# A hybrid decoder layer on 8 cores: the output projection's and FFN2's last chunks by halves, other slots for FFN2's first chunks, and the mean over all squared tiles

### Which function is being tuned?

```python
h = modulate(rmsnorm(x, norm_ffn1), sh1, sc1)
x = x + 0.5 * g1 * swiglu(h, ffn1_w_in, ffn1_w_out)
h = modulate(rmsnorm(x, norm_mix), sh2, sc2)
u, q, k, v, g = jnp.split(h @ w_in_mix, IN_SPLITS, axis=-1)
...
x = x + g2 * (jnp.concatenate([s5_out, ret_out], axis=-1) @ w_out_mix)
h = modulate(rmsnorm(x, norm_ffn2), sh3, sc3)
x = x + 0.5 * g3 * swiglu(h, ffn2_w_in, ffn2_w_out)
y = modulate(rmsnorm(x, norm_final), shift, scale)
```

### What does the change do?

It has four parts.

1. `late_places` gets another order, so FFN2's chunks 0 to 4 take the slots late_eighth, raw1, more0, raw2, raw0 in place of raw2, raw0, raw1, more0, late_eighth (and chunks 10 to 14, 20 to 24, 30 to 32 likewise).
2. The output projection's last two chunks and FFN2's last two are worked half by half: first half of both, second half of the first, the first half's four transposes, second half of the last, the second half's transposes.
3. The mean's products take all eight squared tiles, four as soon as each half is squared. VectorE's two additions and the semaphore `sq2_ready` go; the scaling of all eight tiles is now one step ahead of the wait for the root.
4. In `read_rows` a root of a constant stands between the two copies, so that ScalarE's table for the root is loaded there; its result is read by nobody.

```diff
-        late_places = (2, 0, 1, 8, 7, 9, 3, 4, 5, 6)
+        late_places = (7, 1, 8, 2, 0, 9, 3, 4, 5, 6)
...
                 for b in range(2):
                     act.wait_ge(*((late_done, end - GLU) if b else (rows_done, j + 1)))
                     copy(res_rows[0:OS, 512 * b:512 * (b + 1)], tok[b][0:OS]).then_inc(rows_ready, 1)
+                    if b == 0:
+
+                        fn(rms[:, 0:1], eps_t[:], ACT.Sqrt)
...
                 dve.wait_ge(xo_sum_ready, 2 * j + 2)
-                modulated(gs, xo, sc, slice(0, 4), ALU.mult)
-                dve.wait_ge(xo_sq_ready, 2 * j + 2)
-                st.step(tt(nt_o[:, 0:4], nt_o[:, 0:4], nt_o[:, 4:8], ALU.add))
-                tt(nt_o[:, 0:2], nt_o[:, 0:2], nt_o[:, 2:4], ALU.add).then_inc(sq2_ready, 1)
-                modulated(gs, xo, sc, slice(4, DT), ALU.mult)
+                modulated(gs, xo, sc, slice(0, DT), ALU.mult)
...
+            def out_half(i, b):
+
                 pe.wait_ge(*((glu_ready, i + 1) if i < CT // 2 else (r_ready, 1)))
                 pe.wait_ge(out_hi, i + 1)
                 pe.wait_ge(out_lo, i + 1)
+                for s in range(2):
+                    at = D_MODEL * s + 512 * b
+                    for n, (part, w) in enumerate(((0, whi_out[i]), (1, whi_out[i]), (0, low(OUT + i)))):
+                        ins = mm(tok[b][0:OS], mix_hl[:, 2 * i + s, part], w[:, at:at + 512],
+                                 start=(i == 0 and s == 0 and n == 0), stop=(i == 3 and s == 1 and n == 2))
+                if b == 0 and i == 3:
+                    ins.then_inc(rows_done, 1)
+                if b == 1:
+                    ins.then_inc(late_done, 1)
...
+            def own_mean(j):
+
                 for b in range(2):
...
+                    pe.wait_ge(xo_sq_ready, 2 * j + b + 1)
+                    for t in range(4 * b, 4 * b + 4):
+                        ins = mm(pn0[:, 0:OS], prmv("mean"), nt_o[:, t], start=(t == 0), stop=(t == DT - 1))
+                ins.then_inc(ms2_ready, 1)
...
+            for i in range(2):
                 for b in range(2):
...
+                    out_half(i, b)
+            out_half(2, 0)
+            out_half(3, 0)
+            out_half(2, 1)
+            turn_rows(0, 0)
+            out_half(3, 1)
+            turn_rows(0, 1)
             own_mean(0)
...
+            pe.wait_ge(hid2_ready, HT)
+            late_chunk(FT + HT - 2, rows_of(HT - 2, 0), half2_done)
+            late_chunk(FT + HT - 1, rows_of(HT - 1, 0), rows_done)
+            late_chunk(FT + HT - 2, rows_of(HT - 2, 1), late_done)
+            turn_rows(1, 0)
+            late_chunk(FT + HT - 1, rows_of(HT - 1, 1), late_done)
+            turn_rows(1, 1)
             own_mean(1)
```

More of the change, by code:

```diff
@@ L1669, in _ @@
             own_projection(PG, tok[1])
[L1671 to L1678, removed]
+            pe.wait_ge(on_ready, 1)
+            for h in range(HEADS):
+                ins = nc.tensor.transpose(tok[2][:, OS * h:OS * (h + 1)], on[0:OS, h], ident[0:OS, 0:OS])
+            ins.then_inc(onturn, 1)
+            pe.wait_ge(g_ready, 1)
+            def out_half(i, b):
                 pe.wait_ge(*((glu_ready, i + 1) if i < CT // 2 else (r_ready, 1)))
@@ L1681, in _ @@
                 pe.wait_ge(out_lo, i + 1)
-                for b in range(2):
[L1683 to L1687, removed]
-                    if i == 3 and b == 0:
-                        ins.then_inc(rows_done, 1)
@@ L1690, in _ @@
-                ins.then_inc(late_done, 1)
-            def turn_rows(n):
-                for b in range(2):
-                    pe.wait_ge(rows_ready, 2 * n + b + 1)
-                    for m in range(4 * b, 4 * b + 4):
-                        ins = nc.tensor.transpose((own_a, own_b)[b][:, OS * (m % 4):OS * (m % 4 + 1)], res_rows[0:OS, P * m:P * (m + 1)],
-                                                  ident[0:OS, 0:OS])
-                    ins.then_inc(rows_turned, 1)
-            turn_rows(0)
@@ L1703, in own_mean @@
-            def own_mean(j):
-                pe.wait_ge(sq2_ready, j + 1)
-                for t in range(2):
-                    ins = mm(pn0[:, 0:OS], prmv("mean"), nt_o[:, t], start=(t == 0), stop=(t == 1))
-                ins.then_inc(ms2_ready, 1)
+                for s in range(2):
[3 more added lines that the diff above has]
+                                 start=(i == 0 and s == 0 and n == 0), stop=(i == 3 and s == 1 and n == 2))
@@ new lines, in out_half, with turn_rows @@
+                if b == 0 and i == 3:
+                    ins.then_inc(rows_done, 1)
+                if b == 1:
+                    ins.then_inc(late_done, 1)
+            def turn_rows(n, b):
+                pe.wait_ge(rows_ready, 2 * n + b + 1)
+                for m in range(4 * b, 4 * b + 4):
+                    ins = nc.tensor.transpose((own_a, own_b)[b][:, OS * (m % 4):OS * (m % 4 + 1)], res_rows[0:OS, P * m:P * (m + 1)],
+                                              ident[0:OS, 0:OS])
+                ins.then_inc(rows_turned, 1)
@@ L1718, in turn_hidden, with late_chunk @@
                 ins.then_inc(ht_turned, 1)
-            def late_chunk(n, parts, done=late_done, ready=None):
+            def late_chunk(n, parts, done, ready=None):
                 c = UP2 + n
@@ L1739, in _, with rows_of @@
                     late_chunk(n, [(ffn2_bank(i), nf_hl[:, 4 * (n % 2) + k], 512 * k, n % 2 == 0 and k == 0, n % 2 == 1 and k == 3) for k in range(4)],
-                               ready=tiles_ready)
+                               late_done, ready=tiles_ready)
                 if i:
                     turn_hidden(i - 1)
-            for i in range(HT):
+            def rows_of(i, b):
+                return [(tok[b], hid_o[:, 2 * i + s], D_MODEL * s + 512 * b, i == 0 and s == 0, i == HT - 1 and s == 1) for s in range(2)]
+            for i in range(HT - 2):
                 pe.wait_ge(hid2_ready, i + 1)
-                parts = [(tok[b], hid_o[:, 2 * i + s], D_MODEL * s + 512 * b, i == 0 and s == 0, i == HT - 1 and s == 1)
-                         for b in range(2) for s in range(2)]
-                if i < HT - 1:
-                    late_chunk(FT + i, parts)
-                else:
-                    late_chunk(FT + i, parts[0:2], rows_done)
-                    late_chunk(FT + i, parts[2:4])
+                late_chunk(FT + i, rows_of(i, 0) + rows_of(i, 1), late_done)
                 if i == 0:
                     turn_hidden(HT - 1)
-            turn_rows(1)
+            pe.wait_ge(hid2_ready, HT)
[5 more added lines that the diff above has]
+            turn_rows(1, 1)
             own_mean(1)
```

6 lines of the change are left out of this document (3 added, 3 removed).

### Where does the old version spend its time?

One profiled execution on the slowest core, in us unless ns is written; L12 is line 12 of the kernel. 1 busy time (PEld: TensorE's weight loads), 2 busy tenths in 40 slices (PEclk: granted clock), 3 DMA queues, 4 the chain that ended last, 5 costly groups with the idle time before them and its releaser, 6 DMA issues.

```text
span 686.5 us, 8174 instructions; the slowest of 8 cores (676.9 to 686.5 us)
## 1 busy us (share of the span) xinstructions
PE 640.0 (93%) x3068; PEld 483.6 (70%) x3068; DVE 543.2 (79%) x804; ACT 256.7 (37%) x316; POOL 193.5 (28%) x278
## 2 busy tenths in 40 slices
PE   4799999999999899999999899999996995999994
PEld 0127888888887688888888689877874973666563
DVE  0348989999689899999996676557799678998874
ACT  1346234322211113221332345681301615877662
POOL 0000003999999999940000000340000000000000
PEclk9899999999999999999999999999999997999997
DMA  9995696879476665564754222322544349999970
GB/s 264 330 336 163 193 243 175 214 232 292 154 196 189 208 250 235 205 238 150 280 206 147 63 76 94 122 107 78 215 163 146 126 130 317 313 346 330 345 271 20
DMA packets 20631, 140.04 MB, mean 204 GB/s; under 512 B 2544, under 2 KB 2800, under 8 KB 5488
## 3 DMA queue, kind: packets, MB, share of 16 engines
q1 hardware_dynamic: 20592, 139.52, 62.2%
HBM read 138.61 MB, written 0.90 MB: 203 GB/s over the span
## 4 chain that ended last, share of the span: by engine, by line
PE 70%; DVE 13%; DMA 11%; issue 3%; ACT 2%; SPq 1%; DVEq 0%; ACTq 0%
PE acc L1372 26%; PE acc L1377 13%; PE acc L1728 5%; PE acc L1530 5%; DVE pn L784 4%; DMA late<-in_ada_pe 4%; DMA raw<-in_down 3%; DMA late_eighth<-in_down 3%; PE acc L1731 3%; PE acc L1410 2%; PE pn L1728 2%; PE pn L1530 2%; PE acc L1475 2%; DVE wlo L981 1%; DMA raw<-in_up 1%
## 5 line engine op out<-in xcount | busy, mean ns | idle before, releaser
L784 DVE SCALAR_TENSOR_TENSOR pn<-ada,c_row 128x1024 f32<-128x1024 f32 x144 | 184.0, 1278 | 3.2
L1372 PE MATMUL acc<-hl,whi 128*128 128x512 f32 x672 | 164.3, 396 | 0.0
L1372 PEld LDWEIGHTS acc<-hl,whi 128*128 128x128 f32 x672 | 126.6, 188 | 30.9
L507 ACT ACTIVATE whi<-raw 128x2048 fp32r<-128x2048 f32 (+2 forms) x48 | 81.1, 1693 | 60.9 <-DMA raw<-in_down 42.4
L981 DVE TENSOR_TENSOR wlo<-raw,whi 128x2048 fp32r<-128x2048 f32 (+2 forms) x41 | 83.9, 2047 | 12.9 <-ACT whi L507 10.5
L1377 PE MATMUL acc<-hl,wlo 128*128 128x512 f32 x336 | 85.5, 396 | 0.0
L1372 PE MATMUL acc<-hid,whi 128*128 128x512 f32 x308 | 74.6, 397 | 2.9 <-ACT whi L507 2.9
L1377 PEld LDWEIGHTS acc<-hl,wlo 128*128 128x128 f32 x336 | 63.3, 188 | 15.4
L507 ACT ACTIVATE hid<-h 128x512 fp32r<-128x512 f32 x22 | 13.9, 633 | 154.0 <-DVE h L1005 154.0
L1372 PEld LDWEIGHTS acc<-hid,whi 128*128 128x128 f32 x308 | 57.9, 189 | 17.7 <-ACT whi L507 3.7
L488 POOL TENSOR_TENSOR hl<-h,hl 128x256 fp32r<-128x256 f32 (+1 forms) x16 | 12.6, 789 | 142.1 <-ACT hl L507 141.9
(11 more groups left out here) (363 smaller groups left out, 1073.7 us busy)
## 6 DMA issues: line engine op xcount, KB each, us to landing
ada<-in_ada SPq DMA_DIRECT2D x36, 1024.0 KB, 6.1
raw<-in_up SPq DMA_DIRECT2D x30, 1024.0 KB, 9.0
raw<-in_down SPq DMA_DIRECT2D x16, 704.0 KB, 6.8
raw<-in_proj SPq DMA_DIRECT2D x8, 1024.0 KB, 4.9
late<-in_up SPq DMA_DIRECT2D x8, 1024.0 KB, 21.1
ada_pe<-in_ada_pe SPq DMA_DIRECT2D x4, 1024.0 KB, 11.7
late<-in_ada_pe SPq DMA_DIRECT2D x4, 1024.0 KB, 27.9
more<-in_up SPq DMA_DIRECT2D x4, 1024.0 KB, 17.0
```

What stands on the lines that cost most here:

```text
L507: return fn(out, in_, ACT.Copy, scale=scale)
L784: ins = stt(out=junk, in0=ada[i % 2][:, k], scalar=1.0, in1=c_row[:, c], op0=ALU.mult, op1=ALU.mult, accum_out=mod[:, ADA_DVE[2 * i + k], ...
L1372: mm(bank(n), w_of(whi[c % HI], t), rhs[:, t, part], start=(t == 0 and part == 0), stop=False)
```

### What were the times without the change?

| | |
|---|---|
| time, median of 3 runs (lowest to highest) | 688.14 us (687.96 to 688.33) |
| time of the profiled execution | 688.24 us |
| its span on the slowest core, core 5 | 686.5 us |
| spans of the 8 cores | 676.9 to 686.5 us |
| busy in the span: TensorE, VectorE, ScalarE, GpSimd | 93%, 79%, 37%, 28% |
| moved by DMA | 140.04 MB, 204 GB/s on average |

### What did the forecast say?

Bound: late FFN2 loads holding a split and the rows' copies, then TensorE's pace with one stall. 3.15 (FFN2 earlier) + 1.51 (stall) + 0.62 (end) = 5.28 us off 688.24 gives 683.0 us, range 680.6 to 685.2.

### Faster or slower?

The kernel now needs 0.92% less time.

The changed kernel takes 682.28 us (median of 4 runs, 680.41 to 682.84) against 688.24 us for the kernel before (4 runs, 687.96 to 691.30): a ratio of 0.9908, 95% interval 0.9884 to 0.9931. It is faster by about 6 us, 0.9%; 683.0 us was forecast, with a range from 680.6 to 685.2. In some executions the cores of one die run at a lower granted clock and the time is some per cent longer; the medians and ratios of this document leave these out.

What follows compares the result with a forecast made beforehand.

Steps and rivals of the forecast that it cites:

- the loads' hole: Loads' queue: nothing issued from the output projection's last load, about 526.2 us, until FFN2's chunk 0 at 556.36.
- the late split: ScalarE before FFN2: chunk 1's split waited 2.02 us for its load, rows' copies behind it; removal worth about 2.2 us.
- the stall: Inside FFN2: TensorE idles 1.51 us at 647.56 behind a late load; forecast to go.
- They catch it once: FFN2: loads, slower than TensorE, use up their lead and hold it once, 1.51 us idle at 647.56.
- One sign of being wrong: End of the kernel: a core other than 5 or 0 being the last would show the forecast wrong.
- from E to F: From the output projection's last product end (E, 568.20 us before) to FFN2's first product (F, 578.48 before, 575.33 forecast).
- E': End of products in the changed kernel: 0.44 us later at the output projection, 568.65; root forecast at E' + 4.04.
- Halves and mean: Both places: part of FFN2's 3.15 us earlier start beyond the late split's 2.2, plus 0.62 at the end.
- The early root: ScalarE between the two copies, both places: table load of 1.28 us fits without a wait and gains nothing.
- The clock did not hold into FFN2: FFN2's chunk 0: rival said full clock holds, up to 2.33 us more gained, 680.6 us; chance 0.18.
- The case that the early loads don't help: Output projection: first copy still waits for the split, TensorE for that copy; only 0.62 left, 687.6 us; chance 0.08.
- The slower rival: FFN2's first chunks: TensorE stays at 1.2 GHz, three chunks give 690.0 us; chance 0.04.

Runs made afterwards that it cites:

- experiment 1: The kernel before with only the new order of slots; mean stretch (output projection's first product to core's last instruction) 124.37 us against 127.72.
- experiment 12: The kernel before with chunk 1's split moved behind the rows' work on ScalarE and VectorE, slots and loads as before; mean stretch 127.25 us, ratio 1.0021.
- experiment 11: The changed kernel without the small root that loads the root's table early; root at E + 4.11 us on core 7 in place of 4.02.
- filled pauses: The changed kernel plus eight unread TensorE products between output projection and FFN2 and two at FFN2's end; 680.05 us, stretch 121.73 to 121.84 on every core.
- experiment 2: The changed kernel with the old order of slots; 687.04 us, ratio 1.0025 to the kernel before.
- experiment 7: The changed kernel plus six unread TensorE products behind the mean, ahead of FFN2; time within 679.55 to 679.94 us, FFN2's first chunk 3.12 to 3.15.

### Why was the prediction right, step by step?

**The bound.** Right: the loads' hole, the late split and the stall were what the slow cores had more than the fast ones. Cores 0 and 5 had stretches of 129.92 and 129.64, core 1 had 125.16; with the new slots alone all eight lie within 0.93 us. "They catch it once" holds for TensorE alone: before, ScalarE waited on core 5 for nearly every chunk from 621 us on, and with the new slots for none. One sign of being wrong came, a core other than 5 or 0 as the last: with the slow cores' extra gone, it is decided by when a core begins the output projection and how slowly it works FFN2's first chunk.

**The slots.** The loads went 31.5, 15.6 and 12.0 us ahead of the output projection, against 30.7, 15.9 and 12.1 by the prediction's times. That they cost nothing was right: the mean start of the output projection did not move (553.46 us before, 553.14 now), though core 5's transfers did not all stand idle; its DMA share was 0.60 from 532 to 541 us and 0.00 from 541 to 556. The size was off: of the prediction's sum, 2.2 (the late split) and 1.51 (the stall), 3.71 us in all, was the slots' part; on core 5 they alone took off 2.95 from E to F, 2.16 within FFN2 and 0.47 behind it, some 5.6 us. The term that was too small is the late split. VectorE, before and with the slots alone:

```profile
568.85 2.29 DVE L1309 TENSOR_TENSOR wlo<-raw,whi 128x2048 fp32r<-128x2048 f32 x1 [1.64 <-ACT whi L507]
571.06 0.55 DVE L1284 TENSOR_TENSOR gs<-acc,mod 128x32 f32<-128x32 f32 x2
```

```profile
562.05 2.29 DVE L1309 TENSOR_TENSOR wlo<-raw,whi 128x2048 fp32r<-128x2048 f32 x1 [1.57 <-ACT whi L507]
564.26 0.55 DVE L1284 TENSOR_TENSOR gs<-acc,mod 128x32 f32<-128x32 f32 x2
```

```profile
562.58 0.56 DVE L1284 TENSOR_TENSOR gs<-acc,mod 128x32 f32<-128x32 f32 x2 [1.54 <-PE acc L1697]
```

The first two rows are core 5 before, the next two core 1 before, the last core 5 with the slots alone. The rows' scaling on VectorE (L1284) stood behind the remainder of the same late chunk (L1309), so VectorE held the rows longer than ScalarE's copies did: it began them 2.86 us behind E on core 5, and 0.31 behind E once the load was early. The 2.2 is the difference of core 5's 10.28 us from E to F to the 8.1 of core 1, which was taken as undisturbed, as the expectation of experiment 1 says (8.1 on every core). But core 1's VectorE began at E + 1.17, 0.86 late as well, which the difference leaves out. The two terms have one cause, as the prediction had it: experiment 12 took the first alone by order, and the wait grew within FFN2; only earlier loads remove both.

**Half by half.** E was to come 0.44 later; it came 11.63 - 11.35 = 0.28 later, because the last half chunk's next product begins 0.24 us behind the first transpose (564.17 to 564.41), not at the end of the group's 0.44. The root was put at E' + 4.04 and came at E' + 4.01 to 4.04 on all eight cores, at both places: that the mean's last group runs at full clock was right. FFN2 from its first product to its last was to take 97.16 - 1.51 + 0.44 = 96.09 us; it took 96.10 on core 7, which is luck, and 95.69 on the mean.

**The mean and the end.** Halves and mean together were to bring 3.15 - 2.2 + 0.62 = 1.57 us; over the slots alone they bring 124.37 - 123.67 = 0.70: 0.56 up to FFN2's start, where 3.15 - 2.2 = 0.95 was forecast, and 0.13 behind it, where 0.62 was. This is the term that was over-sized. Part of it: on core 5 the mean before took 1.15 us, at half clock, at both places, and with the slots alone the same pair takes 0.73 and 0.67, so a part of what was written down for the products came back with the slots. The total, 5.28 forecast and 5.51 measured on the slowest cores' stretches, was right in part by luck, because these two errors have opposite signs; the rest of the 7.83 us between the two profiled executions lies ahead of the output projection. There is luck in the time too: on the mean of the cores the gain is 4.05, and beside each other on another chip it was 3.9 us. The 682.28 us near the forecast 683.0 rest also on the 688.24 us of the first comparison.

**The early root.** Its load took 1.28 us and the small root followed at once, 563.60 + 1.28 to 564.90; the second copy at 566.04 did not wait. The extra drain of the Trainium skill, "ScalarE: Activation LUTs", section "What ACT_TABLE_LOAD costs", shows neither here nor in experiment 11, where the load stands right ahead of the root: 1.30 us from its start to the root's. The prediction called the early root worth nothing; it is worth 0.1 us at each place, with halves, and with whole chunks it holds the second copy up by 0.63 us; what that costs in time was not run by itself.

**The rivals.** The clock did not hold into FFN2, as the forecast said, and chunk 0 stayed slow. What it would give if it held was put at up to 2.33 us; filled pauses gave 1.88 on the stretch. The 2.33 set chunk 0's time up to its own last product (5.14) against a later chunk's 2.81. From start to next start core 5's took 4.98, and at full clock a first chunk takes 3.12: 1.86. The case that the early loads don't help is experiment 2: its mechanism came as written (TensorE waits for the first copy), but that its 687.04 us lie near the 687.6 is a coincidence, since the kernel before was 2.4 us faster beside it than the one the sum began with. The slower rival did not come: the clock is back within 578 to 579 us, as FFN2's first chunk ends.

### What carries over to other kernels?

A wait for a late load moves when the order is changed, and goes only when the load gets more lead; look for a slot that was free long before, and count the split ahead of FFN2 and the stall within it as one debt. Work in halves pays only when every step behind it takes halves too: halves with a reduction that needs both lost 0.43 us here, and the reduction in parts gained 0.14 with whole chunks, where the table's load stood in its way. When two terms of a sum rest on the slowest core alone, run each alone: the sum here was right and its parts were not. And before a faster core is taken as the undisturbed one, look at every engine on it: core 1's copies were on time, its VectorE was not.

### What did the runs show of the hardware?

A pause of 2.67 us on TensorE, with two of 0.7 us shortly ahead of it, cost more than itself: in the changed kernel's two profiles the granted clock fell to 0.50 on all cores, 1.1 to 2.9 us before FFN2 began, and the first chunk took 4.63 to 5.18 us to the next one's start in place of 3.12. With the six unread products of experiment 7 it stayed at 1.00 on seven cores. On core 7 it fell while they ran:

```profile
569.50 2.71 PE L1702 MATMUL acc<-prm 128*128 128x128 f32 x12
```

They took 2.71 us instead of 1.54, and the clock was back at 0.97 for 573 to 574 us; FFN2's first chunk, from 572.34, then took 3.15 us. The slow time had gone into work that nobody waits for.

A stall within a busy stretch can be paid twice: on core 3 of experiment 12, 3.11 us of idle time with the clock at 0.50 from within it on stood in an FFN2 that was 5.98 us longer than with the slots alone. Not every such stall does it, and its length does not tell: on core 5 of that run one of 3.21 us left the clock at 1.00, and FFN2 was 3.84 us longer; the 1.51 us of the earlier trace rows left the clock of 649 to 655 us at 1.00.
